# Sixteen adaLN tiles moved from the first attention into the first MLP, with set-up batches, stores and query evacuations in another order

## The chip, the cores and the metric

The kernel runs on the 8 NeuronCores of one Trainium2 chip. Every core runs the same program on its own tokens, and no core waits for another. The metric is device time in microseconds of the slowest core. A core has TensorE (PE), ScalarE (ACT), VectorE (DVE), GpSimd (POOL) and SyncE (SP). Each works through its own queue in program order and waits on semaphores. SP and POOL also start the DMA transfers.

## The reference

One inference step of a two-layer backbone. Per layer, cut to what matters here:

```
mod = silu(cond) @ w_ada + b_ada            # 6 vectors of 1024: sh1 sc1 g1 sh2 sc2 g2
h = rmsnorm(x) * (1 + sc1) + sh1
dq, dk, dv, gq, gk, gv, u, cq, ckv, kr = split(h @ w_in)
mix = concat(diff_attention, gqa, ssm_mixer(u), mla) @ w_out
x = x + g1 * mix
h = rmsnorm(x) * (1 + sc2) + sh2
x = x + g2 * (relu(h @ w1) ** 2) @ w2
```

The state-space mixer needs tables (decays, input, output and diagonal matrices) that are computed from its parameters before a layer's attention. New keys, values and states are outputs too.

## The kernel before

**Tiling.** A core holds 1536 tokens as three groups g of 512 columns, with the 1024 features as 8 chunks of 128 partitions. The conditioning product `w_ada` of a layer is 48 tiles of 128 output features. A tile is 8 matmuls with 2 moving columns and one DVE add. In layer 0 the first 16 tiles are made in the set-up.

**Set-up and input projection of layer 0.** DVE forms the normalised input per group (`dve_h`), PE computes u and V early (`pe_early`), ACT evacuates them (`act_early`), SP stores V to `ndgv` (`sp_early`); the staging buffers of V are written again only when the group before has been stored. Between these lie four batches j = 0..3 of table building: DVE products (`prod`), PE transposes and products (`tr`, `mm`), ACT copies of the transposes, DVE diagonal matrices (`mm`), POOL's own products (`prod`), and SP's three stores to `prm_dr` (`out`). All results of a batch sit in single buffers. So POOL's products, ACT's copies and DVE's diagonal matrices of batch j wait for store j-1, and PE's transposes of batch j for ACT's copies of batch j-1. After batch 3, POOL loads two more `win` tiles, clears the query buffer (`zero`, which needs store 3), and issues some 45 further loads and a clear of V. Then come the last four `win` tiles. `inproj_order` writes out the projection's steps for all engines: M is a tile's matmuls, RAW its copy to a staging buffer that SP stores (two buffers), T0 the rotary products, COMB the sum on PE, EV the copy into the query or key buffer.

**Attention.** `attention_orders` is a planner. It lists scores, exponentials and value products as the main stream and puts side work between them: the state-space steps, the `ada` tiles (least urgent) and the output weights `wo`. All side work on PE shares PSUM bank 7. A tile is loaded by POOL (`adai`) once the tile two before it has been multiplied (two buffers), and planned to land 6 us later. The first two, loaded ahead, are planned at 2 and 3 us. PE runs the written order and stops where a tile has not landed. Layer 0 has 48 tiles here (32 of its own, 16 of layer 1), layer 1 has 32.

**MLP.** Four quarters q of 48 slots: 24 W1 tiles and then 24 W2 tiles, 8 matmuls a slot, 192 slots a layer. POOL loads two W1 halves at slots 24, 72, 120 and two W2 halves at 48, 96, 144 (the W2 loads at 96 are first used at slot 120). In layer 0 the table batches of layer 1 run beside it at the slots of `BUILD_AT`; DVE does one piece of the oldest step begun per slot, and a `prod` has 12 pieces:

```
"zero": 146
BUILD_AT["prod", j] = 52 + 20 * j
BUILD_AT[x] = 64 + 20 * j + 2 * n     # tr 0, tr 1, mm 0, mm 1
```

Of the kernel before, what the change touches and what calls it, by code (L numbers as in the profile page):

```python
# [276 lines left out]
def attention_orders(ada):  # L277

    work = attention_work(ada)
    ended = {("prm", 0): 14.0, ("prm", 1): 16.0, ("tile", 0): 2.0, ("tile", 1): 3.0}  # L280
    left = {e: [x for x in work if work[x][0] == e] for e in ("pe", "act", "dve", "pool")}
# [8 lines left out]
    bank = None  # L290
# [80 lines left out]
def _emit(book):  # L371
# [353 lines left out]

    ADA = [[(0, n) for n in range(16, 48)] + [(1, n) for n in range(16)], [(1, n) for n in range(16, 48)]]

# [338 lines left out]

    def ev_on_dve(stage, t):
        return stage in ON_DVE or (stage == "EV" and t == "dq1")

# [25 lines left out]
    LASTM = [s for s in ORDER if s[0] == "M"][-1]  # L1095
    LASTV = [s for s in ORDER if s[0] in ("N", "CAST", "T", "T0", "UT") or ev_on_dve(s[0], s[1])][-1]
    LASTA = [s for s in ORDER if s[0] in ("SQ", "RAW", "R") or (s[0] in EVS and not ev_on_dve(s[0], s[1]) and not (s[1] == "gk" and s[2] == 2))][-1]

    def VOUT(l):
# [60 lines left out]
    def ev_key(l, stage, t, g):  # L1160
        return (v_in if ev_on_dve(stage, t) else a_in, (l, stage, t, g))

# [21 lines left out]
    def act_early(l, g, parts="uv"):  # L1184
        for i in range(2 if "u" in parts else 0):
            for w in sACT.new((pe_in, (l, "u", i, g)), *([(pe_ada, ADA[0][-1])] if l else [])):
                act.wait_ge(*w)
            act.copy(uT[:, i, :, 64 * g:64 * g + 64], bank((6 * g + i) % 4).rearrange("p (k s) -> p s k", s=8)).then_inc(
                *a_in.mark((l, "u", i, g)))
        for k in range(4 if "v" in parts else 0):  # L1190
            n = 4 * g + k
            kt = 4 + n
            ps = bank((6 * g + 2 + k) % 4)
            for w in sACT.new((pe_in, (l, "v", k, g)), *([(d_vst[k], (l, n - 4))] if g else [])):
                act.wait_ge(*w)
            act.copy(vst[k], ps[:, 0:384]).then_inc(*a_in.mark((l, "vs", k, g)))
            act.copy(V5[:, kt, 0:2, 0:3:2, :], ps[:, 0:256].rearrange("p (r a d) -> p r a d", r=2, a=2))
            act.copy(V5[:, kt, 2:4, 0:3:2, :], ps[:, 256:384].rearrange("p (r d) -> p r d", r=2).unsqueeze(2)
                     .to_broadcast([128, 2, 2, 64])).then_inc(*a_in.mark((l, "v", k, g)))
# [87 lines left out]
    def act_inproj(l):  # L1287
# [3 lines left out]
        for st, t, g in ORDER:  # L1291
# [14 lines left out]
            elif st == "R":  # L1306
# [8 lines left out]
                act.activation(out=ri[n % 2], in_=ri[n % 2], func=AF.Exp, scale=-0.5).then_inc(*a_in.mark((l, "R", t, g)))  # L1315
            elif st in EVS and not ev_on_dve(st, t):
                for w in sACT.new(ev_from(l, st, t, g), *(VOUT(l) if st in ("EVK20", "EVK31") else []),
                                  *([(g_sb, (l, "zero"))] if t in QUERIES else [])):
                    act.wait_ge(*w)
                for dst, src in ev_parts(st, t, g):  # L1320
                    ins = act.copy(dst, src)
                ins.then_inc(*a_in.mark((l, st, t, g)))

    def dve_inproj(l):
# [17 lines left out]
        for st, t, g in ORDER:  # L1342
# [49 lines left out]
            elif st == "T":  # L1392
                for w in sDVE.new((v_in, (l, "N", t, g))):
                    dve.wait_ge(*w)
                products(st, t, g, zi[ZNO[t, g] % 2], 2, 3)
            elif st in EVS and ev_on_dve(st, t):
                for w in sDVE.new(ev_from(l, st, t, g), *(VOUT(l) if st == "EVKR" else []),
                                  *([(g_sb, (l, "zero"))] if t in QUERIES else [])):
                    dve.wait_ge(*w)
                for dst, src in ev_parts(st, t, g):  # L1400
                    ins = dve.tensor_copy(dst, src)  # L1401
                ins.then_inc(*v_in.mark((l, st, t, g)))

    def sp_inproj(l):
        for st, t, g in ORDER:
            if st == "RAW":
# [3 lines left out]
                dst, src = (nkr_d[l, :, g, :], raw[n % 2][64:96, :]) if t == "kr" else (ndk_d[l, int(t[2]), :, g, :], raw[n % 2])  # L1410
                sp.dma_start(out=dst, in_=src).then_inc(*d_raw[n % 2].mark((l, n)))
            elif st == "N" and t in ("ckv", "gk"):
                n = ZNO[t, g]
# [538 lines left out]
    for j in range(4):  # L1952
        BUILD_AT["prod", j] = 52 + 20 * j
        for n, x in enumerate((("tr", j, 0), ("tr", j, 1), ("mm", j, 0), ("mm", j, 1))):
            BUILD_AT[x] = 64 + 20 * j + 2 * n

# [36 lines left out]
    def tensor_program():  # L1993
# [16 lines left out]
        for l in range(2):  # L2010
# [36 lines left out]
            for q in range(4):  # L2047
                for g in range(3):
                    for j in range(8):
# [3 lines left out]
                        for st in build_steps(l, q * 48 + g * 8 + j):  # L2053
                            pe_build(1, st)
                for g in range(3):
                    if q == 3 and g == 2:
                        for c in range(8):
                            pe_sum(*nxt, 0, c)
                    for f in range(8):
                        pe_w2_tile(l, q, g, f)  # L2060
                        for st in build_steps(l, q * 48 + 24 + g * 8 + f):
                            pe_build(1, st)
            for c in range(8):
                pe_sum(*nxt, 1, c)
# [90 lines left out]
    def vector_program():  # L2155
# [59 lines left out]
        for l in range(2):  # L2215
            if l == 0:
                dve_h("n1", 0, 0)
                built(0, "mm")
                built(1, "prod")
                dve_h("n1", 0, 1)  # L2220
            dve_h("n1", l, 2)
            if l == 0:
                built(1, "mm")
                for j in (2, 3):
                    built(j, "prod")
                    built(j, "mm")
            dve_inproj(l)
# [8 lines left out]
            dve_scale(l, 1)  # L2236
            if l == 0:
                dve_scale(1, 0)
            dve_oproj(l, 0)
# [4 lines left out]
            for q in range(4):  # L2244
                for g in range(3):
                    for j in range(8):
                        dve_w1_tile(l, q, g, j)
                        dve_piece(l, q * 48 + g * 8 + j)
                    if q == 0 and g == 0:
                        dve_h("n2", l, 2)  # L2250
                for g in range(3):
                    if q == 3 and g == 2:
                        if l == 0:
                            dve_h("n1", 1, 0)
                        else:
                            dve_fin(0)
                    for f in range(8):
                        dve_w2_tile(l, q, g, f)
                        dve_piece(l, q * 48 + 24 + g * 8 + f)
            if l == 0:  # L2260
# [6 lines left out]
    def gpsimd_program():  # L2267
# [14 lines left out]
        for l in range(2):  # L2282
# [8 lines left out]
            for op in ORDERS[l]["pool"]:  # L2291
                pool_aux(l, op)
            for w in sPOOL.new((pe_pv_c, (l, len(STEPS) - 1))):
                pool.wait_ge(*w)
            for n in range(4):
                pool_chunk(l, n)
            for s in range(192):
                if s % 48 == 24 and s < 144:
                    pool_chunk(l, 4 * (s // 48) + 4)
# [9 lines left out]
    def sync_program():  # L2309
# [14 lines left out]
        for l in range(2):  # L2324
            sp_early(l, 0)
            if l == 0:
                sp_build(0, ("out", 1))

            for w in sSP.new(h_done("n1", l, 2), *([(d_park, 2)] if l else [])):
                sp.wait_ge(*w)  # L2330
            sp.dma_start(out=rope, in_=rope_d).then_inc(*d_rope.mark(l))
            sp_early(l, 1)
            if l == 0:
                sp_build(0, ("out", 2))
            sp_early(l, 2)
            if l == 0:
                sp_build(0, ("out", 3))
            sp_attention(l)
# [220 lines left out]
```

## Time and profile before

| | us |
|---|---|
| profiled execution, device time | 1913.55 |
| its span, slowest core | 1912.5 |
| spans of the 8 cores | 1895.1 to 1912.5 |
| mean granted TensorE clock of the cores | 0.930 to 0.943 |
| timed runs | 1926.63, 1937.8, 1987.33 (median 1937.8) |

The span runs from the first to the last instruction of the slowest core, and 1.05 us lie around it. The stages of layer 0 on that core: set-up and projection to 277.66, attention to 593.97, output projection and MLP to about 1033. Layer 1 has the same attention from 1198.79 to 1495.11.

### The profile page before, as it was taken

What the parts mean: (1) busy time and instruction counts of PE and PEld (TensorE: products, weight loads), DVE (VectorE), ACT (ScalarE), POOL (GpSimd) and SP (SyncE); (2) the same over time, 40 slices, a digit from 0 to 9 for tenths busy, and PEclk for the clock granted to TensorE, in tenths of its full rate; (3) what the DMA queues carried; (4) which work ended last, traced back from release to release, by engine and by line L of the source; (5) the groups of instructions that cost most, each with busy time, mean ns of one, the idle gap of its engine ahead of it and who ended that gap; (6) DMA issues with size and microseconds to landing.
All of it is one profiled execution on the core that took longest, in us unless ns stands there. A gap on an engine that the chain in (4) does not pass through costs nothing.

```text
span 1912.5 us, 25490 instructions; the slowest of 8 cores (1895.1 to 1912.5 us)
## 1 busy us (share of the span) xinstructions
PE 1588.8 (83%) x7766; PEld 714.5 (37%) x7766; DVE 1069.2 (56%) x1965; ACT 880.4 (46%) x1263; POOL 510.9 (27%) x658
## 2 busy tenths in 40 slices
PE   1668668776887999999998777887788999999995
PEld 0343224333233344444443322334332444444442
DVE  6663658994453666565335257699734473242334
ACT  3635468776682432111124466787777431202123
POOL 4255505775111002232310310377710100000000
PEclk9878789998998999999999888899999999999997
DMA  9854614445427152323232840534531502223203
GB/s 172 224 143 115 81 37 85 106 88 84 102 66 147 36 111 45 67 48 86 67 87 105 178 92 0 113 82 91 86 90 45 118 15 45 55 45 78 45 1 132
DMA packets 91108, 163.14 MB, mean 85 GB/s; under 512 B 36336, under 2 KB 55408, under 8 KB 84704
## 3 DMA queue, kind: packets, MB, share of 16 engines
q0 software_dynamic: 37616, 76.11, 25.0%
q1 hardware_dynamic: 53360, 85.40, 13.8%
q8 instruction: 67, 1.10, 0.2%
q14 instruction: 65, 0.53, 0.1%
HBM read 195.55 MB, written 42.01 MB: 124 GB/s over the span
## 4 chain that ended last, share of the span: by engine, by line
PE 55%; DVE 17%; issue 9%; DMA 7%; POOL 5%; ACT 5%; SPq 0%; DVEq 0%; ACTq 0%; POOLq 0%
PE pp L1938 17%; PE pp L1914 16%; PE pp L1488 5%; PE pp L1509 4%; DMA Ur<-wada 4%; PE pp L1892 3%; DVE Qr L817 2%; PE pp L1597 2%; PE pp L1235 2%; DVE Xr L1698 2%; DVE Xr L1635 1%; DVE Xr L1619 1%; PE pp L633 1%; ACT Nr L627 1%; DVE Qr L1401 1%
## 5 line engine op out<-in xcount | busy, mean ns | idle before, releaser
L1522 ACT ACTIVATE Xr<-pp 128x1024 bf16<-128x1024 f32 x416 | 411.2, 1023 | 144.4 <-PE pp L1488 137.8
L1914 PE MATMUL pp<-Hr,Vr 128*128 128x512 bf16 x1536 | 341.5, 383 | 0.0
L1938 PE MATMUL pp<-Kr,Vr 128*128 128x512 bf16 x1536 | 338.0, 382 | 0.0
L1924 ACT ACTIVATE Vr<-pp 128x512 bf16<-128x512 f32 x192 | 114.3, 597 | 442.2 <-PE pp L1914 429.9
L1509 PE MATMUL pp<-Xr,Vr 128*128 128x512 bf16 (+1 forms) x896 | 262.2, 374 | 47.1 <-DVE Xr L1635 47.1
L1488 PE MATMUL pp<-Qr,Kr 128*128 128x512 bf16 (+1 forms) x896 | 258.2, 377 | 31.0 <-DVE Qr L1401 15.8
L1947 DVE SCALAR_TENSOR_TENSOR Xr<-pp,mod_sb,Xr 128x512 f32<-128x512 f32 x192 | 143.1, 750 | 161.7 <-PE pp L1938 160.8
L1914 PEld LDWEIGHTS pp<-Hr,Vr 128*128 128x128 bf16 x1536 | 151.1, 99 | 182.7 <-issue 6.0
L1938 PEld LDWEIGHTS pp<-Kr,Vr 128*128 128x128 bf16 x1536 | 150.8, 98 | 182.4 <-issue 4.7
L1930 DVE TENSOR_TENSOR Kr<-Vr 128x512 bf16<-128x512 bf16 x192 | 90.1, 477 | 192.9 <-ACT Vr L1924 192.8
L1235 PE MATMUL pp<-Hr,Xr 128*128 128x512 bf16 x480 | 130.7, 425 | 21.2 <-DVE Xr L1361 10.7
L1509 PEld LDWEIGHTS pp<-Xr,Vr 128*128 128x128 bf16 x896 | 88.1, 99 | 157.1 <-issue 77.2
L1488 PEld LDWEIGHTS pp<-Qr,Kr 128*128 128x128 bf16 x896 | 74.4, 99 | 150.0 <-issue 130.0
L627 ACT ACTIVATE Nr<-Xr 128x512 bf16<-128x512 f32 x96 | 56.3, 621 | 160.3 <-PE pp L633 141.0
L817 DVE TENSOR_TENSOR Qr<-Qr 128x512 f32<-128x512 f32 (+4 forms) x155 | 98.7, 661 | 10.8 <-ACT Qr L785 6.3
L672 DVE SCALAR_TENSOR_TENSOR Nr<-Xr,mod_sb,Nr 128x512 f32<-128x512 f32 x96 | 71.8, 766 | 58.0 <-ACT Nr L652 48.3
L1736 POOL DMA_DIRECT2D Ur<-wada x80 | 46.0, 575 | 207.3 <-PE pp L730 203.1
L1966 POOL DMA_DIRECT2D Vr<-w x16 | 8.7, 546 | 302.6 <-PE pp L1914 302.0
L1892 PE MATMUL pp<-Hr,Kr 128*128 128x512 bf16 x384 | 86.8, 388 | 1.0 <-DVE Xr L1901 0.6
L1235 PEld LDWEIGHTS pp<-Hr,Xr 128*128 128x128 bf16 x480 | 50.4, 107 | 90.7 <-issue 47.6
L1635 DVE COPY Xr<-pp 64x512 f32<-64x512 f32 x96 | 66.1, 688 | 1.3
L1968 POOL DMA_DIRECT2D Vr<-w x16 | 8.6, 541 | 207.2 <-PE pp L1938 206.0
(215 smaller groups left out, 2036.8 us busy)
## 6 DMA issues: line engine op xcount, KB each, us to landing
Vr<-w POOLq DMA_DIRECT2D x32, 1024.0 KB, 10.4
Ur<-wada POOLq DMA_DIRECT2D x80, 256.0 KB, 4.2
Xr<-xT SPq DMA_DIRECT2D x6, 2048.0 KB, 13.7
Xr<-prm_dr SPq DMA_DIRECT2D x16, 512.0 KB, 4.3
Xr<-tab_dr SPq DMA_DIRECT2D x16, 384.0 KB, 5.0
xpark<-Xr SPq DMA_DIRECT2D x3, 2048.0 KB, 6.5
Xr<-xpark SPq DMA_DIRECT2D x3, 2048.0 KB, 10.3
yT<-Xr SPq DMA_DIRECT2D x3, 2048.0 KB, 6.3
```

Source lines behind the costliest of these rows:

```text
L817: return chain(dve.tensor_tensor(out=out, in0=a, in1=b, op=op), key)
L1235: ins = pe.matmul(bank(b), lhsT=ring[n % RING][:, c, :], rhs=Ht[:, c, g * 512:(g + 1) * 512], start=(c == 0), stop=(c == 7))
L1488: ins = pe.matmul(PP[i % 2][:, at:at + n], lhsT=Kt[:, kt, kc], rhs=Qt[:, g, hs, qc], start=(at % 512 == 0), stop=True, skip_group_check=True)
L1509: ins = pe.matmul(bank(obank(u, e))[:, qc], lhsT=V4[:, vt, h["v"], 64 * e:64 * e + 128], rhs=pT[i % 3][:, at:at + n], start=(k == 0 and j ...
L1522: act.activation(out=pT[i % 3], in_=PP[i % 2][:, :], func=AF.Exp, scale=UNITS[u][1]["sc"]).then_inc(*a_ex.mark((l, i)))
L1635: dve.tensor_copy(Ob[u % 2][here, :], b[here, :]).then_inc(*v_un.mark((l, u, i)))
L1892: ins = pe.matmul(bank(b), lhsT=wo[f][:, c, :], rhs=Ht[:, c, g * 512:(g + 1) * 512], start=(c == 0), stop=(c == 7))
L1914: ins = pe.matmul(bank(b), lhsT=W1V[n % 4][:, c, m0:m0 + 128], rhs=Ht[:, c, g * 512:(g + 1) * 512], start=(c == 0), stop=(c == 7))
L1924: act.activation(out=rl[n % 4], in_=bank(PBANK["w1", l, q, g, j]), func=AF.Relu).then_inc(*a_rl.mark((l, q, g, j)))
L1930: dve.tensor_tensor(out=aT[:, j, g * 512:(g + 1) * 512], in0=rl[n % 4], in1=rl[n % 4], op=MUL).then_inc(*v_w1.mark((l, q, g, j)))
L1938: ins = pe.matmul(bank(b), lhsT=W2V[2 + j // 4][:, j % 4, f * 128:(f + 1) * 128], rhs=aT[:, j, g * 512:(g + 1) * 512], start=(j == 0), sto ...
L1947: dve.scalar_tensor_tensor(out=Xt[:, g, f, :], in0=bank(PBANK["w2", l, q, g, f]), scalar=mod[:, l, 40 + f, cd:cd + 1], in1=Xt[:, g, f, :], ...
```

## The change

In layer 0's attention the planner now places 32 tiles, and both layers' first two tiles are planned to land at 26 and 27 us in place of 2 and 3. The 16 tiles of layer 1 (sh1 and sc1) move to slots 10, 13, ..., 55 of the first MLP, in the same two buffers. Layer 1's build steps on PE move three slots. In the set-up of layer 0, DVE's products of batches 2 and 3 come earlier, the rope load goes ahead of store 1, store 2 behind the V stores of group 2 and store 3 behind the sixth raw-key store. In both layers three of the six evacuations of dq0 and dq1 are on DVE: (dq0, 1), (dq1, 0), (dq1, 2), where all three of dq1 were. Each call of `ev_on_dve` gets g as well (those hunks and the unchanged lines are cut).

```diff
-    ended = {("prm", 0): 14.0, ("prm", 1): 16.0, ("tile", 0): 2.0, ("tile", 1): 3.0}
+    ended = {("prm", 0): 14.0, ("prm", 1): 16.0, ("tile", 0): 26.0, ("tile", 1): 27.0}
...
-    ADA = [[(0, n) for n in range(16, 48)] + [(1, n) for n in range(16)], [(1, n) for n in range(16, 48)]]
+    ADA = [[(l, n) for n in range(16, 48)] for l in range(2)]
+
+    def ada_slot(n):
+        return 10 + 3 * n
+
+    def ada_at(l, slot):
+        return [n for n in range(16) if l == 0 and ada_slot(n) == slot]
+
+    def pe_ada_mlp(n):
+        for w in sPE.new((d_ada[n % 2], ("m", n)), *hold[7]):
+            pe.wait_ge(*w)
+        pe_ada_tile(lambda kc: adab[n % 2][:, kc, :], bank(7)[:, 0:2], True).then_inc(*pe_ada.mark((1, n)))
+        hold[7] = [(v_ada, (1, n))]
+
+    def dve_ada_mlp(n):
+        for w in sDVE.new((pe_ada, (1, n))):
+            dve.wait_ge(*w)
+        dve.tensor_scalar(mod[:, 1, n, :], bank(7)[:, 0:2], cols[:, 1, C_ADA + n:C_ADA + n + 1], None, op0=ADD).then_inc(
+            *v_ada.mark((1, n)))
+
+    def pool_ada_mlp(n):
+        for w in sPOOL.new((pe_ada, (1, n - 2) if n >= 2 else ADA[0][n - 2])):
+            pool.wait_ge(*w)
+        pool.dma_start(out=adab[n % 2], in_=wada_d[1, n]).then_inc(*d_ada[n % 2].mark(("m", n)))
...
-    def ev_on_dve(stage, t):
-        return stage in ON_DVE or (stage == "EV" and t == "dq1")
+    def ev_on_dve(stage, t, g):
+        return stage in ON_DVE or (stage == "EV" and (t, g) in (("dq0", 1), ("dq1", 0), ("dq1", 2)))
...
                 sp.dma_start(out=dst, in_=src).then_inc(*d_raw[n % 2].mark((l, n)))
+                if l == 0 and n == 5:
+                    sp_build(0, ("out", 3))
...
-            BUILD_AT[x] = 64 + 20 * j + 2 * n
+            BUILD_AT[x] = 67 + 20 * j + 2 * n
...
(tensor_program, after each W1 tile and each W2 tile; W1 shown)
                             pe_build(1, st)
+                        for n in ada_at(l, q * 48 + g * 8 + j):
+                            pe_ada_mlp(n)
...
(vector_program)
                 dve_h("n1", 0, 1)
+                built(2, "prod")
             dve_h("n1", l, 2)
             if l == 0:
                 built(1, "mm")
-                for j in (2, 3):
-                    built(j, "prod")
-                    built(j, "mm")
+                built(3, "prod")
+                built(2, "mm")
+                built(3, "mm")
...
-            if l == 0:
-                dve_scale(1, 0)
...
                         dve_w1_tile(l, q, g, j)
+                        for n in ada_at(l, q * 48 + g * 8 + j - 1):
+                            dve_ada_mlp(n)
...
                         if l == 0:
+                            for w in sDVE.new((v_ada, (1, 15))):
+                                dve.wait_ge(*w)
+                            dve_scale(1, 0)
                             dve_h("n1", 1, 0)
...
(gpsimd_program)
                 pool_aux(l, op)
+            if l == 0:
+                pool_ada_mlp(0)
+                pool_ada_mlp(1)
             for w in sPOOL.new((pe_pv_c, (l, len(STEPS) - 1))):
...
             for s in range(192):
+                for n in ada_at(l, s - 1):
+                    if n + 2 < 16:
+                        pool_ada_mlp(n + 2)
...
(sync_program)
             sp_early(l, 0)
-            if l == 0:
-                sp_build(0, ("out", 1))
...
             sp.dma_start(out=rope, in_=rope_d).then_inc(*d_rope.mark(l))
+            if l == 0:
+                sp_build(0, ("out", 1))
             sp_early(l, 1)
+            sp_early(l, 2)
             if l == 0:
                 sp_build(0, ("out", 2))
-            sp_early(l, 2)
-            if l == 0:
-                sp_build(0, ("out", 3))
             sp_attention(l)
```

## Rows read from the trace of the kernel before

**Rows 1.** The page, part 4: shares of the chain that ended last, by engine.

```profile
PE 55%; DVE 17%; issue 9%; DMA 7%; POOL 5%; ACT 5%; SPq 0%; DVEq 0%; ACTq 0%; POOLq 0%
```

**Rows 2.** Windows over both attentions: us, busy PE, PEld, DVE, ACT, POOL, clock, DMA share, GB/s.

```profile
277.66:593.97 316.31, 247.83 (x1454) 108.24 (x1455) 202.43 (x422) 231.92 (x266) 147.80 (x218) 0.95 0.46 90
1198.79:1495.11 296.32, 247.40 (x1327) 105.07 (x1328) 197.73 (x402) 229.51 (x262) 133.04 (x196) 0.95 0.37 82
```

**Rows 3.** The chain in order of time, 84 to 280 us: start, us, what.

```profile
107.93 12.91 DMA prm_dr<-Qr
...
135.19 3.48 DMA prm_dr<-Qr
...
171.72 10.36 POOL Qr L1055
...
215.43 6.68 DMA Xr<-win
```

**Rows 4.** Timeline of SP's queue, set-up: start, duration, line, transfer.

```profile
110.06 0.56 SPq L2331 DMA_DIRECT2D Xr<-rope  x1
```

**Rows 5.** Timeline of ACT, set-up; in brackets the idle time before and its releaser.

```profile
127.52 0.48 ACT L1196 COPY Kr<-pp 128x384 f32<-128x384 f32 x1 [18.87 <-DMA ndgv<-Kr]
...
162.93 0.59 ACT L1305 COPY Xr<-pp 128x512 f32<-128x512 f32 x1 [6.69 <-DMA ndk<-Xr]
```

**Rows 6.** Timeline of DVE, set-up and input projection of layer 0.

```profile
91.60 2.21 DVE L672 SCALAR_TENSOR_TENSOR Nr<-Xr,mod_sb,Nr 128x512 f32<-128x512 f32 x2 [11.08 <-ACT Nr L652]
...
106.92 7.89 DVE L817 TENSOR_TENSOR Qr<-Qr 128x512 f32<-128x512 f32 x11
...
127.98 10.25 DVE L817 TENSOR_TENSOR Qr<-Qr 128x512 f32<-128x512 f32 x11
...
268.56 8.42 DVE L1401 CAST Qr<-pp 32x512 bf16<-32x512 f32 x12
```

**Rows 7.** Timeline of POOL, set-up: the sixth win tile.

```profile
171.16 0.53 POOL L1427 DMA_DIRECT2D Xr<-win  x1 [13.30 <-PE pp L1235]
```

**Rows 8.** Timeline of PE, set-up: the first transposes of batch 3.

```profile
139.29 1.94 PE L998 MATMUL pp<-Qr 128*128 128x128 f32 x8 [14.07 <-DVE Qr L963]
```

**Rows 9.** Timeline of PE, attention of layer 0: three of the ada tiles.

```profile
291.78 0.34 PE L730 MATMUL pp<-csT_sb,Ur 128*128 128x2 bf16 x8 [1.52 <-DMA Ur<-wada]
...
492.10 0.35 PE L730 MATMUL pp<-csT_sb,Ur 128*128 128x2 bf16 x8 [6.18 <-DMA Ur<-wada]
...
557.74 0.34 PE L730 MATMUL pp<-csT_sb,Ur 128*128 128x2 bf16 x8
```

**Rows 10.** Line L730: PE's idle time for tiles, layer 0, then layer 1 (us, times).

```profile
  DMA Ur<-wada: 23.2, 7
...
  DMA Ur<-wada: 5.3, 2
```

**Rows 11.** Line L1736, layer 0: how long a tile's load takes.

```profile
DMA to landing us min/median/max: 3.4/4.3/13.4
```

**Rows 12.** Line L1867, layer 0's attention: the residual's reloads (durations in ns, first to last start).

```profile
L1867 SPq DMA_DIRECT2D Xr<-xT x3: 328/333/430, 479.2 to 591.3; - x3
```

**Rows 13.** PE's waits, 660 to 1030 us: us in total, times, longest.

```profile
PE pp L998 <- DVE Qr L963: 10.5, 4, 4.1
```

**Rows 14.** Timeline of POOL, first MLP: batch 2 begins, then the W2 loads.

```profile
837.11 1.06 POOL L1040 TENSOR_TENSOR Qr<-Qr 128x512 f32<-128x512 f32 x1 [22.16 <-DMA prm_dr<-Qr]
...
851.74 1.15 POOL L1968 DMA_DIRECT2D Vr<-w  x2 [1.11 <-issue]
```

**Rows 15.** Line L1968 in that window: landing of those two loads.

```profile
DMA to landing us min/median/max: 9.2/11.3/13.4
```

**Rows 16.** Timeline of PE, first MLP: W2 of quarter 2, from slot 120, and batch 3.

```profile
885.66 8.80 PE L1938 MATMUL pp<-Kr,Vr 128*128 128x512 bf16 x40
898.60 1.09 PE L998 MATMUL pp<-Qr 128*128 128x128 f32 x4 [4.14 <-DVE Qr L963]
899.48 5.72 PE L1938 MATMUL pp<-Kr,Vr 128*128 128x512 bf16 x16
```

More of the change, by code:

```diff
@@ L1095, in _emit @@
     LASTM = [s for s in ORDER if s[0] == "M"][-1]
-    LASTV = [s for s in ORDER if s[0] in ("N", "CAST", "T", "T0", "UT") or ev_on_dve(s[0], s[1])][-1]
-    LASTA = [s for s in ORDER if s[0] in ("SQ", "RAW", "R") or (s[0] in EVS and not ev_on_dve(s[0], s[1]) and not (s[1] == "gk" and s[2] == 2))][-1]
+    LASTV = [s for s in ORDER if s[0] in ("N", "CAST", "T", "T0", "UT") or ev_on_dve(*s)][-1]
+    LASTA = [s for s in ORDER if s[0] in ("SQ", "RAW", "R") or (s[0] in EVS and not ev_on_dve(*s) and not (s[1] == "gk" and s[2] == 2))][-1]
     def VOUT(l):
@@ L1160, in ev_key @@
     def ev_key(l, stage, t, g):
-        return (v_in if ev_on_dve(stage, t) else a_in, (l, stage, t, g))
+        return (v_in if ev_on_dve(stage, t, g) else a_in, (l, stage, t, g))
     def pe_early(l, g, parts="uv"):
@@ L1185, in act_early @@
         for i in range(2 if "u" in parts else 0):
-            for w in sACT.new((pe_in, (l, "u", i, g)), *([(pe_ada, ADA[0][-1])] if l else [])):
+            for w in sACT.new((pe_in, (l, "u", i, g)), *([(pe_ada, (1, 15))] if l else [])):
                 act.wait_ge(*w)
@@ L1315, in act_inproj @@
                 act.activation(out=ri[n % 2], in_=ri[n % 2], func=AF.Exp, scale=-0.5).then_inc(*a_in.mark((l, "R", t, g)))
-            elif st in EVS and not ev_on_dve(st, t):
+            elif st in EVS and not ev_on_dve(st, t, g):
                 for w in sACT.new(ev_from(l, st, t, g), *(VOUT(l) if st in ("EVK20", "EVK31") else []),
@@ L1395, in dve_inproj @@
                 products(st, t, g, zi[ZNO[t, g] % 2], 2, 3)
-            elif st in EVS and ev_on_dve(st, t):
+            elif st in EVS and ev_on_dve(st, t, g):
                 for w in sDVE.new(ev_from(l, st, t, g), *(VOUT(l) if st == "EVKR" else []),
@@ L2062, in tensor_program @@
                             pe_build(1, st)
+                        for n in ada_at(l, q * 48 + 24 + g * 8 + f):
+                            pe_ada_mlp(n)
             for c in range(8):
@@ L2258, in vector_program @@
                         dve_w2_tile(l, q, g, f)
+                        for n in ada_at(l, q * 48 + 24 + g * 8 + f - 1):
+                            dve_ada_mlp(n)
                         dve_piece(l, q * 48 + 24 + g * 8 + f)
```

## The prediction

> **What bounds the kernel now.** I read the page's shares of the chain first: PE holds 55% of it, DVE 17%, plain issue time 9%, DMA 7%, POOL and ACT 5% each [rows 1]. No engine is the bound throughout, so each stage is asked for itself. The windows over the two attentions come next: layer 0 takes 316.31 us and layer 1 takes 296.32, yet PE is busy for 247.83 and 247.40 [rows 2]. The 20 us between them are thus waiting, not the 16 extra tiles' work. In the set-up the chain runs through the parameter stores, the clearing of the query buffer and the last win tiles [rows 3]; there I read the queues one by one [rows 4 to 8]. For the tiles I took PE's waits and the landing times [rows 9 to 12], for the MLP PE's waits and POOL's queue [rows 13 to 16].
>
> **Set-up of layer 0.** What goes: DVE stands idle for 11.08 us before 91.60, where it waits for group 2's norm, while its eleven large products of a batch take 7.89 alone [rows 6]. Batch 2's twelve (12 x 0.72 = 8.6) fit in there. Batch 3's products then end near 115.6 (106.92 + 7.89 + the small one) where they ran until 138 before, and PE's transposes of batch 3 lose their 14.07 us of waiting for DVE [rows 8]. What is late next is POOL. Its products of batch 3 need store 2, which landed at 135.19 + 3.48 = 138.67 [rows 3], and it stood idle for 13.30 before the sixth win tile at 171.16 [rows 7], so it had finished them by 157.86. The clearing at 171.72 needs store 3 and cannot come before that either. If PE's 14.07 pass through whole, it starts near 158. From there on POOL's clearing (10.36), loads and win tiles set the rest and merely shift: **-14**.
>
> Stores on SP: V's second eviction on ACT waited 18.87 for the store of V, and the raw key copies 6.69 [rows 5]. With store 3 behind the sixth raw store SP no longer holds the raw stores up, but store 3 now waits for SP to come to it. Two issues of 0.56 each [rows 4] and a landing like store 2's 3.48 make 4.6, so the lower bound is -9. Store 1 took 12.91 with the rope issued 2 us behind it [rows 3, 4]; ahead of it, the rope may let it come nearer to 3.48 or push it back. I take nothing for this and keep -17 (some 3 us of the 9.4 won) in the range. Bounds: -9 to -17.
>
> One thing speaks against moving batch 2's products. Eleven took 7.89 alone and 10.25 beside POOL's own products [rows 6], and in the new place they run partly beside POOL's batch 1. By the rows 2.4 us of lengthening at most ends them at 91.5, still no later than group 2's start at 91.60, so I price it at nothing. The Trainium skill, SBUF — State Buffer, section "Who interferes with whom", says that a DVE instruction with two SBUF inputs and a GpSimd instruction that reads SBUF exclude each other, and that the loser stands still for the whole instruction. By that rule an overlap throughout would make group 2 some 2 us late and the whole sum about -17; the two rows agree in direction.
>
> **Query evacuations.** Twelve at DVE's end of the projection take 8.42, 0.70 each [rows 6]. Of those dq0's (g 1) can go earlier and dq1's (g 1) go to ACT, so that four of twelve leave the tail: 2.8 at most per layer, 2.5 taken, as ACT's pieces overlap. Twice: **-5** (0 if ACT is last there, -5.6 at best).
>
> **Attention.** Taking 16 tiles out of layer 0 makes its work layer 1's. By the two windows that is -20 [rows 2]; PE's waits for tiles, 23.2 against 5.3, tell nearly the same, 17.9 [rows 10]. But both plans also change: the first two tiles are planned 24 us later. The one early wait that this corrects is 1.52 [rows 9], and the shift does not remove loads, it moves the chain of loads back. With two buffers and six planned us a load, some six tiles leave the first 26 us and go to the end. There the output weights and the residual's reload, first issued at 479.2 [rows 12], share the DMA engines. A tile issued just before that kept PE waiting for 6.18 at 492.10 [rows 9], and after a wait of 4.14 in another place two slots (16 matmuls) took 5.72 where 40 took 8.80 [rows 16], so 5.72 - 3.52 = 2.2 more went with a wait. I charge layer 0 with 8.4 for one more such wait, and layer 1, where the plan is now the same, with half, 4, as I know it less (0 to 8). Sum: -20 + 8.4 + 4 - 1.5 = **-9**; bounds -21.5 (no new wait, first wait won) and -4 (8 in both, nothing won).
>
> **First MLP.** (a) The 16 tiles: 0.34 each at most [rows 9], PE busy, +5. (b) Their loads go through POOL's queue at every third slot. A slot is 8.80/5 = 1.76 us [rows 16]; a tile is issued two tiles ahead, so it has about six slots, 10.6 us. Landing is 4.3 in the median and 13.4 at most [rows 11]; a W load lands after 9.2 to 13.4 [rows 15], and a tile queued right behind one may share that. Two tiles fall there: (14 - 10.6) x 2 with rounding down for the second, +4 (0 to 8). The DVE add of a tile is hidden beside the slot's evacuation; bank 7 alternates with the build steps, which I price at nothing (a fraction of a slot, if the add is late). (c) Build steps three slots later: PE's four waits for DVE's products, 10.5 us [rows 13], go, with one 2.2 of slow slots: -12.7. (d) The same shift turns an order round. The second diagonal step of batch j stood at 70 + 20j, ahead of the products of batch j+1 at 72 + 20j; it now stands at 73 + 20j, behind them. DVE does one piece of the oldest step begun per slot, and products have twelve pieces, so the step ends some 14 slots later, 24.6 us. The store of batch j goes out as much later, and ACT's copies of batch j+1 wait for it: PE waits perhaps a slot each for three batches, 3 x 1.8 = +5.4 (0 to 9). (e) POOL's batch 2 waited for such a store until 837.11, and the W2 loads behind it in POOL's queue went out from 851.74 [rows 14]. The second of the two landed by 851.74 + 0.57 (half of 1.15) + 13.4 = 865.7 at worst, 20.0 ahead of the need at 885.66 [rows 15, 16]. With 24.6 taken from it, it is 4.6 late, and a 2.2 of slow slots behind it: +7 (0 to +10). Sum: 5 + 4 - 12.7 + 5.4 + 7 = **+9**; bounds -8 (5 - 12.7, all else at nothing) and +19. Layer 1's scale, moved into quarter 3, costs nothing beside 24 slots of W2.
>
> **Sum.** -14 - 5 - 9 + 9 = **-19**. The profiled execution of 1913.55 (span 1912.5 and 1.05 around it) becomes 1894.5. The two lower timed runs, 1926.63 and 1937.8, have the mean 1932.2, 1% above it; the third, 1987.33, stands 2.6% above both and I leave it out. Predicted: **1913**.
>
> **Rivals.** *B, the tiles meet nothing large.* The planner's new end leaves them ahead of the reload, and W2 keeps its slack because store j takes less than 14 slots more. Then -14 - 5 - 21.5 and +2 in the MLP (+9 without W2's 7): -38.5, **1894**. For it: the median landing of 4.3. Against it: the order of the steps is plain in the numbers of the slots. Chance 0.2. *C, the set-up and the attention give their lower bounds only,* because store 3 stands behind the raw stores and the plans' ends are loaded: -9 - 5 - 4 + 9 = -9, **1923**. The Trainium skill, DMA: Bandwidth & Descriptors, section "Queues, rings and completion order", has each DMA engine consume one queue's descriptors in ring order; by it store 1 starts behind the whole rope, which leans to this case, and no row before shows that order. Chance 0.2. *D, slower: every pair of MLP tiles lands like the one that took 13.4,* since W1 and W2 loads are in flight beside it. It decides from a landing of 10.6 on. Seven pairs at 13.4 + 0.6 of issue - 10.6 = 3.4 give 24, and seven times 2.2 of slow slots give 15: +39 in place of (b)'s +4, so -19 + 35 = +16, **1948**. The median of 4.3 speaks against it. Chance 0.05. *E, it doesn't do what it says:* first tiles planned late were hardly late (1.52), so the shift only reorders; this lies inside my forecast, whose attention term halves for it. The remaining 0.05 is mishap on both sides.
>
> **How the numbers follow.** The forecast has 0.5. The bounds of all terms add to -52 and +6; both ends at once are unlikely, so I reach from B with some room, -41, to C with some, +1. Against the two timed runs that is 1886 to 1938 with their own spread. 2%, 38 us, is about what a measurement of this kernel tells from no change. B alone straddles -38.5: half of its 0.2, and a little of the forecast's lower end, give 0.17 faster. D and mishaps reach +16 mostly: slower 0.03. The rest is 0.80.
>
> **What would show it.** Right: the clearing of the query buffer starts near 158, and attention begins some 16 us earlier; no 14 us wait of PE for batch 3; attention about 306 and 300 us with a tile wait of over 4 us behind the residual's reload; in the first MLP no PE waits for the products (L963 before), but waits of ACT or PE on the parameter store, POOL's batch 2 after 855, and PE idle for W2 near slot 120. Wrong: a clearing later than 163 (store 1 or 3 is then the late one), attention of layer 0 at or below 296, PE idle at slots 10 to 55 for tiles beyond 8 us, or DVE's diagonal steps ending before the next products, which would take (d) and (e) away and leave the MLP near -4.

## The result: slower by 1.2%, and the profile after

The changed kernel takes 1946.86 us in the median of ten runs (1941.11 to 1957.48), the kernel before 1925.12 in ten. The ratio is 1.0122, with a 95% interval of 1.0098 to 1.0146: some 23 us slower, where 19 us less were forecast (1913, in a range of 1886 to 1938). In some executions of these kernels the cores of one die show a lower granted clock and take longer; ratios and intervals are of the other executions, and of store3_early, whose trace fell on such an execution, only the undisturbed cores 4 to 7 are read. The profiled execution of the changed kernel took 1949.22, its slowest core (core 5) 1948.2.

I cut both traces of all eight cores into stages, each from its first matmul to the first of the next, and took the median of the eight cores:

| stage, us | before | after | difference | forecast |
|---|---|---|---|---|
| set-up and projection, layer 0 | 275.6 | 270.9 | -4.7 | -14 |
| attention, layer 0 | 313.8 | 315.8 | +2.0 | -15.6 |
| first MLP | 379.7 | 394.0 | +14.4 | +9 |
| attention, layer 1 | 296.8 | 314.5 | +17.8 | +1.5 |
| the four others | | | -1.2 | 0 |

(The forecast's -5 for the evacuations stands in the two attentions, where PE's wait for them lies.) The medians of one execution's stages add to +28, the timed runs give +23. Either way the large miss is in the attentions, and layer 1's is the plainest, since its work is the same in both kernels.

The windows over the two attentions of the changed kernel, columns as in [rows 2], on its slowest core:

```profile
274.45:591.77 317.32, 251.04 (x1327) 104.74 (x1328) 201.02 (x402) 228.82 (x262) 132.41 (x196) 0.93 0.36 76
1213.08:1530.44 317.36, 255.23 (x1326) 106.43 (x1327) 201.04 (x402) 229.26 (x262) 132.45 (x196) 0.92 0.36 77
```

Both now last 317. Layer 1's matmuls, as many as before, are busy for 255.23 where they were for 247.40 [rows 2]: 7.8 more, at a mean granted clock of 0.92 instead of 0.95. In the median of the eight cores it is less, 251.3 against 247.0. The rest is waiting. PE's waits in layer 0's attention, then in layer 1's (line, releaser, us in total, times, longest):

```profile
PE pp L753 <- DMA Ur<-wada: 17.7, 2, 15.5
...
PE pp L1513 <- DVE Qr L1424: 4.5, 1, 4.5
```

```profile
PE pp L753 <- DMA Ur<-wada: 15.6, 2, 9.2
```

Layer 1's waits for tiles went from 5.3 to 15.6 [rows 10]; in the median of the cores from 4.6 to 15.1. These 10.3 and the 7.8 of slower matmuls make 18, and the wait for the last evacuation, 7.9 before and 4.5 now, takes 3.4 off; the stage is 21 longer. Some of what is left is PE's waiting for DVE's state-space steps, 2.2 before and 6.4 now in the median. Layer 0 has 16 tiles fewer and still two waits, one of 15.5 us. The timelines of POOL and SP show what was in flight, first POOL, then SP (start, duration, line, transfer):

```profile
455.73 1.60 POOL L1831 DMA_DIRECT2D Kr<-wout  x3 [1.81 <-PE pp L1513]
457.89 1.05 POOL L1831 DMA_DIRECT2D Kr<-wout  x2 [0.57 <-issue]
458.93 0.55 POOL L1761 DMA_DIRECT2D Ur<-wada  x1
459.45 1.61 POOL L1831 DMA_DIRECT2D Kr<-wout  x3
461.01 0.58 POOL L1761 DMA_DIRECT2D Ur<-wada  x1
```

```profile
460.74 0.52 SPq L1892 DMA_DIRECT2D Xr<-xT  x1
```

Two tiles go out among the eight output weights, and the residual's reload within 6 us of all of them. In the kernel before, POOL's timeline has the last output weight at 460.33, and the reload follows at 479.2 [rows 12]:

```profile
451.79 3.23 POOL L1806 DMA_DIRECT2D Kr<-wout  x6 [1.80 <-issue]
...
460.33 0.57 POOL L1806 DMA_DIRECT2D Kr<-wout  x1
```

On all eight cores and in both layers the reload followed the last output weight by 15 to 21 us, and in the changed kernel the two go out within 2 us of each other. The reload waits for the state-space mixer's last output; in layer 0 it now goes out 186 us into the attention in the median, where it was 202. So the late tiles did not only move back themselves. In the first 40 us of layer 0's attention PE now multiplies two tiles where it multiplied seven, the state-space outputs begin at 30 us where they began at 37 (slowest cores), and the reload that hangs on these came forward, into the output weights. In layer 1 seven tiles are loaded behind the first output weight, where four were.

The chain of that stretch gives the second tile's flight, line L1761 the least, median and longest flight in this attention, and windows the share of the DMA engines (0.56, then 0.99, then 0.50) and the clock (1.00, 0.77, 0.77):

```profile
461.01 25.26 DMA Ur<-wada
```

```profile
DMA to landing us min/median/max: 3.4/3.9/25.3
```

```profile
440.00:456.00 16.00, 13.51 (x88) 5.60 (x87) 5.59 (x13) 14.55 (x18) 8.26 (x11) 1.00 0.56 74
456.00:481.00 25.00, 7.02 (x57) 3.52 (x56) 8.17 (x17) 7.06 (x8) 6.27 (x11) 0.77 0.99 205
481.00:500.00 19.00, 16.81 (x72) 5.81 (x71) 3.88 (x8) 11.43 (x13) 2.98 (x4) 0.77 0.50 79
```

PE's timeline at the end of the wait: pairs of matmuls take 0.96 to 1.06 until 489.9, then 0.60 again. The wait of 15.54 is for the first of the two tiles; the second costs 2.2 more.

```profile
480.45 0.35 PE L753 MATMUL pp<-csT_sb,Ur 128*128 128x2 bf16 x8 [15.54 <-DMA Ur<-wada]
480.67 1.01 PE L1513 MATMUL pp<-Qr,Kr 128*128 128x512 bf16 x2
...
489.93 0.60 PE L1513 MATMUL pp<-Qr,Kr 128*128 128x512 bf16 x2
```

The set-up, which answers to [rows 3] and [rows 7]: the chain's three stores, then SP's raw stores and store 3 behind them, then POOL's sixth win tile and the clearing.

```profile
108.45 12.95 DMA prm_dr<-Qr
...
135.01 6.94 DMA prm_dr<-Qr
...
163.84 5.79 DMA prm_dr<-Qr
```

```profile
143.67 18.98 SPq L1434 DMA_DIRECT2D ndk<-Xr  x6
162.85 0.38 SPq L800 DMA_DIRECT2D prm_dr<-Qr  x1
```

```profile
162.06 0.53 POOL L1452 DMA_DIRECT2D Xr<-win  x1 [6.34 <-PE pp L1258]
169.93 10.35 POOL L1078 MEMSET Qr<- 128x12288 f32 x1 [7.33 <-DMA prm_dr<-Qr]
```

The sixth win tile goes out 9 us earlier than before, but the clearing only 1.8, because it now waits 7.33 for store 3, which stands in SP's queue until the sixth raw store has gone. (These rows are of the slowest core of each trace.) On all eight cores the clearing now starts 0.3 us behind store 3's landing; before, store 3 had landed 13 to 18 us ahead of it.

PE's waits in the first MLP, which answer to [rows 13], and POOL's batch 2 with the W2 loads behind it, which answer to [rows 14]:

```profile
PE pp L753 <- DMA Ur<-wada: 11.1, 2, 6.5
PE pp L1021 <- ACT Qr L826: 5.4, 3, 2.1
PE pp L753 <- DVE mod_sb L743: 4.2, 2, 3.8
PE pp L1963 <- DMA Vr<-w: 3.3, 1, 3.3
```

```profile
879.14 1.06 POOL L1063 TENSOR_TENSOR Qr<-Qr 128x512 f32<-128x512 f32 x1 [30.47 <-DMA prm_dr<-Qr]
...
892.26 1.15 POOL L1993 DMA_DIRECT2D Vr<-w  x2 [0.60 <-POOL Qr L1072]
```

The products' 10.5 us are gone and 24 us of four other waits stand in their place. Counted from the start of the MLP (648.10 before, 643.62 after), batch 2 began at 189 and now begins at 235.5.

### The profile page after: what moved, and what is told of

It reads as the page before. It is cut to its first block, busy times and chain, and to the rows that moved or that the text cites. A ratio compares the mean times of both kernels' runs of the same rounds, so it can differ in the third digit from the quotient of the medians.

```text
span 1948.2 us, 25515 instructions; the slowest of 8 cores (1914.8 to 1948.2 us)
## 1 busy us (share of the span) xinstructions
PE 1605.4 (82%) x7766; PEld 712.8 (37%) x7766; DVE 1067.4 (55%) x1965; ACT 879.1 (45%) x1263; POOL 503.3 (26%) x658
## 4 chain that ended last, share of the span: by engine, by line
PE 54%; DVE 18%; DMA 9%; issue 8%; ACT 5%; POOL 5%; SPq 0%; DVEq 0%; ACTq 0%; POOLq 0%
PE pp L1963 16%; PE pp L1939 15%; PE pp L1513 5%; PE pp L1534 5%; PE pp L1917 4%; DMA Ur<-wada 4%; PE pp L1622 2%; PE pp L1258 2%; DVE Xr L1723 2%; DVE Xr L1644 2%; DMA prm_dr<-Qr 2%; DVE Qr L840 2%; DVE Xr L1660 1%; PE pp L633 1%; ACT Nr L627 1%
## 5 line engine op out<-in xcount | busy, mean ns | idle before, releaser
L1939 PE MATMUL pp<-Hr,Vr 128*128 128x512 bf16 x1536 | 346.2, 386 | 0.0
L1534 PE MATMUL pp<-Xr,Vr 128*128 128x512 bf16 (+1 forms) x896 | 267.1, 380 | 44.1 <-DVE Xr L1660 44.1
L1513 PE MATMUL pp<-Qr,Kr 128*128 128x512 bf16 (+1 forms) x896 | 261.4, 381 | 24.8 <-ACT Xr L1547 13.7
L1955 DVE TENSOR_TENSOR Kr<-Vr 128x512 bf16<-128x512 bf16 x192 | 83.5, 441 | 208.0 <-ACT Vr L1949 208.0
L1258 PE MATMUL pp<-Hr,Xr 128*128 128x512 bf16 x480 | 134.9, 435 | 31.3 <-DVE Xr L1384 10.9
L840 DVE TENSOR_TENSOR Qr<-Qr 128x512 f32<-128x512 f32 (+4 forms) x155 | 89.7, 602 | 11.4 <-ACT Qr L808 6.7
L753 PE MATMUL pp<-csT_sb,Ur 128*128 128x2 bf16 x640 | 27.3, 164 | 64.7 <-DMA Ur<-wada 44.3
L1776 POOL TENSOR_TENSOR Xr<-Xr 128x384 f32<-128x384 f32 x32 | 35.6, 1112 | 167.2 <-DVE Xr L1711 167.0
L1991 POOL DMA_DIRECT2D Vr<-w x16 | 8.7, 545 | 201.9 <-PE pp L1939 201.3
## 6 DMA issues: line engine op xcount, KB each, us to landing
Xr<-xT SPq DMA_DIRECT2D x6, 2048.0 KB, 13.4
```

The lines of the kernel that those rows point to most:

```text
L840: return chain(dve.tensor_tensor(out=out, in0=a, in1=b, op=op), key)
L1258: ins = pe.matmul(bank(b), lhsT=ring[n % RING][:, c, :], rhs=Ht[:, c, g * 512:(g + 1) * 512], start=(c == 0), stop=(c == 7))
L1513: ins = pe.matmul(PP[i % 2][:, at:at + n], lhsT=Kt[:, kt, kc], rhs=Qt[:, g, hs, qc], start=(at % 512 == 0), stop=True, skip_group_check=True)
L1534: ins = pe.matmul(bank(obank(u, e))[:, qc], lhsT=V4[:, vt, h["v"], 64 * e:64 * e + 128], rhs=pT[i % 3][:, at:at + n], start=(k == 0 and j ...
L1939: ins = pe.matmul(bank(b), lhsT=W1V[n % 4][:, c, m0:m0 + 128], rhs=Ht[:, c, g * 512:(g + 1) * 512], start=(c == 0), stop=(c == 7))
L1955: dve.tensor_tensor(out=aT[:, j, g * 512:(g + 1) * 512], in0=rl[n % 4], in1=rl[n % 4], op=MUL).then_inc(*v_w1.mark((l, q, g, j)))
```

## The experiments

Each ratio is against runs of the kernel before on the same chip. Stage times are medians of the eight cores.

**The plan's two landing times, undone and alone.**

```diff
(plan_back, in the changed kernel)
-("tile", 0): 26.0, ("tile", 1): 27.0
+("tile", 0): 2.0, ("tile", 1): 3.0
(plan_alone, in the kernel before)
-("tile", 0): 2.0, ("tile", 1): 3.0
+("tile", 0): 26.0, ("tile", 1): 27.0
```

> The changed kernel with one thing undone: the first two tiles are planned to land at 2 and 3 us again. Theory 1 (the planned lateness moves the last tile loads behind the output weights and the residual's reload, and that alone stretches both attentions): attention of layer 0 falls from 316 to about 294 and of layer 1 from 314 to about 293, no tile wait above 6 us there; the kernel is some 40 us faster than the changed one, 0.991 of the kernel before. Rival (the evacuations on ACT, or the set of tiles, stretch the attentions): layer 1 stays above 308 and the ratio stays near 1.012.

> The kernel before with only the planned landing of the first two tiles at 26 and 27 us. Theory 1: layer 1's attention goes from 295 to about 316, layer 0's, with 48 tiles, from 311 to 325 or more, ratio about 1.018. Rival (the other parts stretch the attentions): both stay within 4 us of before, ratio 1.00.

plan_back: 0.9941 (0.9909 to 0.9973). The attentions take 294.3 and 295.4, which is 21.5 and 19.1 less than in the changed kernel, as theory 1 has it; the whole is 1.8% under the changed kernel's ratio. One tile wait of 7.4 is over the 6 that it allowed. plan_alone: 1.0154 (1.0099 to 1.0209). Layer 1's attention, with nothing else changed, goes from 296.8 to 317.2, layer 0's from 313.8 to 323.0, less there than the 14 expected. PE's tile waits in layer 1 of plan_alone, and in layer 0 and then layer 1 of plan_back:

```profile
PE pp L730 <- DMA Ur<-wada: 16.4, 2, 11.3
```

```profile
PE pp L753 <- DMA Ur<-wada: 8.5, 3, 7.4
```

```profile
PE pp L753 <- DMA Ur<-wada: 5.5, 3, 4.5
```

So two numbers of a plan cost 19 to 21 us in a layer with 32 tiles, and 9 in layer 0 with its 48. The rival falls. The reload follows the output weights by 15 us or more again in plan_back, and stands beside them in plan_alone.

**What the late tile stands behind.**

```diff
(wo_behind, in the changed kernel's planner)
-put(("wo", f), "pool", 0.6, [("score", LAST_LATENT)], 3)
+put(("wo", f), "pool", 0.6, [("score", LAST_LATENT), ("ada", ada - 1)], 3)
(reload_behind, in the changed kernel, first reload on SP)
-for w in sSP.new((g_ax, (l, "yg", 7))):
+for w in sSP.new((g_ax, (l, "yg", 7)), (v_ada, ADA[l][-1])):
```

> The changed kernel (first tiles planned at 26 and 27 us) with the loads of the output weights planned behind the layer's last conditioning tile. Theory 1a (the late tile stands behind the 2 MB of output weights in POOL's own DMA queue): no tile wait above 6 us in either attention, both fall from 316 and 314 to 300 or less, ratio about 0.995. Rival 1b (the residual's reload on SP's queue is what slows the tile): a tile wait of 8 us or more stays and the attentions stay above 310.

> The changed kernel with the first third of the residual's reload issued only after the layer's last conditioning tile. Theory 1a: the tile wait stays above 8 us and the attentions above 310, ratio about 1.010. Rival 1b: tile waits under 6 us, attentions at 300 or less, ratio about 0.995. If both loads share the fault, each of these two runs gives back about half, 305 to 308.

wo_behind: 1.0036 (1.0009 to 1.0064), attentions 304.1 and 303.5. reload_behind: 1.0090 (1.0059 to 1.0120), attentions 311.4 and 307.3. PE's tile waits in layer 0, first wo_behind, then reload_behind:

```profile
PE pp L753 <- DMA Ur<-wada: 5.8, 1, 5.8
```

```profile
PE pp L753 <- DMA Ur<-wada: 11.2, 2, 9.5
```

Neither theory gets all it asked for (300 or less). Each load that is taken out of the stretch helps, the output weights by 11.7 and 11.0 us, the reload by 4.4 and 7.2: the tile waits for what fills the DMA engines together, on its own queue and on SP's. No run takes both out of the changed kernel.

**The first MLP.** Both kernels also have the plan of plan_back, so they are read against its 396.3.

```diff
(mlp_slots)
-return 10 + 3 * n
+return (10, 16, 18, 20, 22, 24, 27, 36, 38, 41, 43, 45, 47, 49, 52, 60)[n]
(build_65)
-BUILD_AT[x] = 67 + 20 * j + 2 * n
+BUILD_AT[x] = 65 + 20 * j + 2 * n
```

> The changed kernel with the tiles planned at 2 and 3 us again (as in plan_back) and the sixteen MLP tiles at slots 10, 16, 18, 20, 22, 24, 27, 36, 38, 41, 43, 45, 47, 49, 52, 60, so that none is needed soon after a W load and the second one not before DVE has added the first. Theory 3 (in the MLP the tiles cost PE the wait for DVE's first addition, 3.8, and the waits behind two W loads, about 10, more than their matmuls): PE's waits in that line fall from about 14 to under 4, the first MLP from 396 to about 384, ratio 0.988. Rival (the tiles' loads slow the W loads wherever they stand): the waits move to W1 or W2, first MLP above 392, ratio 0.994.

> The tiles planned at 2 and 3 us again and layer 1's build steps on PE at 65 + 20j in place of 67 + 20j, so that the second diagonal step (71 + 20j) stands ahead of the next products (72 + 20j) once more. Theory 4 (the turned order delays the stores): PE's waits for ACT's copies (5.4) and the late W2 load (3 to 5 us) go, PE's waits for DVE's products come back at some 4 us in place of 10.5; first MLP 396 to about 389, ratio 0.990. Rival (the stores are late for another reason): W2 wait and ACT waits stay, first MLP above 395.

mlp_slots: 0.9870 (0.9823 to 0.9917), first MLP 380.7. build_65: 0.9914 (0.9887 to 0.9942), first MLP 386.3. PE's waits there, first mlp_slots, then build_65:

```profile
PE pp L1021 <- ACT Qr L826: 5.4, 3, 2.1
PE pp L1963 <- DMA Vr<-w: 2.3, 1, 2.3
...
PE pp L753 <- DVE mod_sb L743: 0.9, 1, 0.9
```

```profile
PE pp L753 <- DMA Ur<-wada: 7.9, 2, 6.2
PE pp L1021 <- DVE Qr L986: 4.7, 3, 2.3
PE pp L753 <- DVE mod_sb L743: 4.2, 2, 3.8
```

The two cures are independent, as theories 3 and 4 say: other slots take away the tile waits and leave ACT's and W2's, the old order of the build steps takes away ACT's and W2's and leaves the tiles'. The rivals fall; in mlp_slots PE waits for no W1 load and 2.3 for a W2 load, no more than in the changed kernel.

**The set-up.**

setup_alone has the changed kernel's hunks of the set-up (`built`, `sp_build` and the rope, as in the diff above) in the kernel before.

```diff
(store3_early, in the changed kernel)
-if l == 0 and n == 5:
+if l == 0 and n == 1:
     sp_build(0, ("out", 3))
(rope_late, in store3_early)
-for w in sSP.new(h_done("n1", l, 2), *([(d_park, 2)] if l else [])):
-    sp.wait_ge(*w)
-sp.dma_start(out=rope, in_=rope_d).then_inc(*d_rope.mark(l))
 if l == 0:
     sp_build(0, ("out", 1))
-sp_early(l, 1)
+    sp_early(l, 1)
+for w in sSP.new(h_done("n1", l, 2), *([(d_park, 2)] if l else [(d_bout, (0, 1, 2))])):
+    sp.wait_ge(*w)
+sp.dma_start(out=rope, in_=rope_d).then_inc(*d_rope.mark(l))
+if l:
+    sp_early(l, 1)
```

> The kernel before with only the set-up's new order (DVE's products, rope, the three stores). Theory 2 (store 3, held in SP's queue behind the sixth raw store, now sets the clearing of the query buffer): the clearing starts at 166 to 170 on most cores where it was 167 to 172.5, attention starts 3 to 7 us earlier (270 to 274 in the median where it was 276.6), ratio 0.997. Rival (the prediction's 14 us are there and something later in the change takes them back): clearing near 158, attention starts near 263, ratio 0.993.

> The changed kernel with store 3 behind the second raw store in place of the sixth. Theory 2: store 3 goes out when POOL's products of batch 3 are done, near 154 in place of 162, the clearing starts near 163 (behind the sixth win tile) and attention starts 6 to 7 us earlier than in the changed kernel, at about 265 in the median; ratio to the kernel before 1.009. Rival (SP held by store 3 delays the raw stores and with them the sixth win tile): the sixth win tile goes out 5 us or more later, clearing again near 168, ratio unchanged at 1.012.

> store3_early (the changed kernel with store 3 behind the second raw store) with the rope load not ahead of store 1 but behind store 1's landing and the V stores of group 1. Theory 2b (the 2 MB of rope is what makes store 1 and V's stores land late, ahead of it as well as behind it): store 1 lands in about 4 us where it took 13 on the slowest core, POOL's batch 2 and store 2 come 6 to 9 us earlier, the clearing starts near 153 where store3_early had 161, attention at about 261 where it had 267; ratio 1.008. Rival (store 1's chain is held by something else, or rope now comes too late for the rotary products): clearing later than 158 or attention not before 266.

setup_alone: 0.9972 (0.9948 to 0.9995), attention starts at 271.5 where it started at 275.6; theory 2 holds, and the clearing starts 0.3 us behind store 3's landing on all eight cores, between 159.8 and 169.2 where 166 to 170 were expected on most. store3_early: on cores 4 to 7 attention starts at 266.7, where it starts at 271.5 in the changed kernel. On core 5, SP's store 3 and POOL's sixth win tile and clearing:

```profile
152.07 0.38 SPq L800 DMA_DIRECT2D prm_dr<-Qr  x1
```

```profile
158.79 0.53 POOL L1452 DMA_DIRECT2D Xr<-win  x1 [5.58 <-PE pp L1258]
160.54 10.34 POOL L1078 MEMSET Qr<- 128x12288 f32 x1 [1.22 <-DMA prm_dr<-Qr]
```

Store 3 goes out 11 us earlier than on that core of the changed kernel, and the wait for it shrinks from 7.33 to 1.22. The ratio of store3_early, 1.0166 (1.0103 to 1.0230), does not show the 5 us; it overlaps the changed kernel's, so for the whole time this part stays unproven. rope_late: 1.0151 (1.0104 to 1.0197), attention at 266.2, not 261. Theory 2b falls. SP's timeline in rope_late has the last part of store 1 and then the rope, and POOL's has batch 2, which waits for that store's landing:

```profile
107.82 0.49 SPq L802 DMA_DIRECT2D prm_dr<-Qr  x1
...
118.94 0.34 SPq L2373 DMA_DIRECT2D Xr<-rope  x1
```

```profile
119.01 1.06 POOL L1063 TENSOR_TENSOR Qr<-Qr 128x512 f32<-128x512 f32 x1 [9.81 <-DMA prm_dr<-Qr]
```

With no rope in flight store 1 still takes 11 us. In the median of the eight cores its last part takes 10.9 before, with the rope behind it, 13.5 in the changed kernel, with the rope ahead, and 11.5 here. Over all traces these medians run from 12.6 to 13.9 with the rope ahead, from 10.7 to 12.3 with it behind, and are 10.1 and 11.5 with it late: the rope ahead costs some 2 us, not the 9 that theory 2b gave it. What makes up the rest (the four win tiles, which POOL loads from about the same moment, the V stores right behind it, or the store's own shape) no run tests. The traces do not settle it: the two quickest landings are on cores where the four began 5.3 us ahead of the store (core 4 before, 6.73) and 2.4 us behind it (core 0 of the changed kernel, 6.18), but with the same 2.4 it took 12.2 on core 5 of wo_behind.

**The evacuations alone.**

```diff
(evac_alone, in the kernel before, with its six callers)
-stage == "EV" and t == "dq1"
+stage == "EV" and (t, g) in (("dq0", 1), ("dq1", 0), ("dq1", 2))
```

> The kernel before with only the other choice of query evacuations. Theory 5 (the term of the sum): PE's wait for DVE's last evacuation at the start of each attention falls from 7.9 to about 4.5, the two attentions together 5 to 7 us shorter, ratio 0.997. Rival (ACT, which takes three more, starts its exponentials as much later): the wait moves to ACT, attentions within 2 us of before, ratio 1.000.

0.9965 (0.9942 to 0.9988), 2 to 11 us. PE's wait at the start of the attentions falls from 7.9 to 4.5 in both; in layer 0:

```profile
PE pp L1488 <- DVE Qr L1401: 4.5, 1, 4.5
```

The attentions of the one profiled execution take 313.9 and 296.2 where they took 313.8 and 296.8, not the 5 to 7 us less that theory 5 gave, so the ratio alone carries the verdict, and where the gain lies is not shown.

**Put together.** best_a has the plan of plan_back, the slots of mlp_slots, the build steps of build_65 and store3_early; best_b adds rope_late and wo_behind.

> The changed kernel with the tiles planned at 2 and 3 us, the MLP slots of mlp_slots, the build steps of build_65 and store 3 of store3_early. If the four theories' parts add: set-up 267, attentions 294 each, first MLP 375 or less, other stages as before, slowest core about 1878; ratio 0.980. If they share a wait (the late W2 load is cured by either of two): 0.985.

> best_a with the rope of rope_late and the output weights of wo_behind. If rope and the output weights each cost what theories 2b and 1a say: attention starts at 261 and no tile waits above 3 us, attentions 290 each, ratio 0.973. If not: the ratio of best_a.

best_a: 0.9808 (0.9770 to 0.9847), 1881.5 us; the parts add (set-up 266.9, first MLP 374.1, attentions 297.4 and 296.9, 3 over the 294 expected). best_b: 0.9697 (0.9660 to 0.9734), 1858.1 us, 3% under the kernel before. Its set-up takes 265.1, so rope_late gave 2 us at most again; the further gain is in the attentions, 286.5 in both, where no core has a tile wait over 2 us. Windows over its attentions and its first MLP:

```profile
265.94:554.08 288.14, 243.64 (x1326) 103.53 (x1327) 198.07 (x402) 229.21 (x262) 133.74 (x196) 0.97 0.40 84
1149.82:1439.98 290.16, 246.96 (x1326) 105.28 (x1327) 198.46 (x402) 229.41 (x262) 133.11 (x196) 0.96 0.39 84
605.96:979.87 373.91, 365.36 (x1841) 173.56 (x1841) 211.30 (x386) 82.81 (x135) 88.31 (x88) 0.99 0.40 81
```

## Why the prediction was wrong

**The failed step is the attention's charge for the planned lateness.** The prediction saw that the shift moves no load away but moves the chain of loads behind the output weights and the reload, and it saw it for both layers. It then charged 8.4 for layer 0 and 4 for layer 1, taking one more wait like the 6.18 of [rows 9]. Measured are 21.5 and 19.1 (plan_back against the changed kernel). Of these, in the medians of the eight cores, PE's waits for tiles are 10.4 and 9.9, and the same matmuls are busy for 7.3 and 6.7 more. Three things were wrong in the charge. It left the reload where [rows 12] had it, at 479.2, and the same plan brought it forward into the output weights. The flight it reckoned with was that of the rows before, 13.4 at most [rows 11], whose tiles met a part of this; with all eight output weights, the other tile and the reload in one stretch, the DMA engines at 0.99, it was 25.3. And the clock's price was taken as 2.2 from one wait of 4; behind waits of 9 to 16 on the slowest core it is some 7 a layer. The 20 us won by taking out 16 tiles was real: plan_back's layer 0 takes 19.5 less than before, evacuations included. The shift gave all of it back, and layer 1 paid the same with nothing to set against it.

**Set-up, -14 against -4.7.** The cap at 157.86 did not come to bear. (It was read loosely, too: 157.86 is the end of the fifth win tile's issue, and POOL's products had ended at 151.4.) Three things stood before it. Store 3 in its new place cost 7.33 of waiting where 4.6 were allowed for; I counted its issue and landing and not that it must wait for the raw copies themselves, whose six stores take SP from 143.67 to 162.65. Store 2 came no earlier, 135.01 in the profile after against 135.19 [rows 3], since it hangs on store 1's 13 us and POOL's batch 2, which DVE's earlier products don't touch; it landed at 142, so POOL's batch 3 started later than before, at 142.09 against 138.81. And the rope ahead of store 1, for which nothing was taken, made that store some 2 us slower in the median. Core 0 shows that the -14 was there to be had: store 1 took 6.18 there, store 3 went out at 151.2, the clearing began at 158.7 and attention at 261.4, 14 us under the median before. The bound of -9 was too good for the median core. The price of nothing for the products' new place was right: in the profile after, DVE's eleven took 7.88 and it then waited 1.82 more for group 2:

```profile
80.65 7.88 DVE L840 TENSOR_TENSOR Qr<-Qr 128x512 f32<-128x512 f32 x11
...
91.82 2.73 DVE L672 SCALAR_TENSOR_TENSOR Nr<-Xr,mod_sb,Nr 128x512 f32<-128x512 f32 x2 [1.82 <-ACT Nr L652]
```

The Trainium skill, SBUF — State Buffer, "Who interferes with whom", had offered a rival price; POOL began batch 1 at 88.38 on that core, when the eleven were all but done, so no run here tests the rule at this place.

**First MLP, +9 against +14.4, within its bounds.** The turned order of the build steps did what the working said: batch 2 began 46 us later into the MLP. PE's waits for tiles (11.1 + 4.2) and the three slots and fourteen pieces reckoned (17 x 1.76 = 30) make 45, an estimate from these rows. ACT's copies cost the 5.4 forecast, the W2 load 3.3 where 5 were forecast, and build_65 takes both away. The tiles were under-priced: 11.1 of waits behind the W1 and W2 loads against 4, and 4.2 that the prediction denied. It called DVE's addition hidden; but bank 7 stays taken until that addition, and DVE's is queued behind the normalisation of group 2. That the sum came near is in part luck: the tiles cost 11 more than priced, the W2 load and its clock 4 less.

**Evacuations, -5:** PE waits 3.4 less in each layer, over the 2.8 that the prediction had as the most, and the ratio gives 2 to 11 us; the stages of the profile show 1 us at most. The sign is right, the size stays open.

**The rivals.** D gave 1948, near the time measured, by a mechanism that did not happen: two tiles of the MLP were late, not seven pairs, and the time it put there was lost in the attentions. C leaned on store 1 starting behind the rope. The Trainium skill, DMA: Bandwidth & Descriptors, "Queues, rings and completion order", has descriptors of one queue taken in order on each DMA engine. The medians of store 1 agree with that in direction (13.5 behind the rope, 10.9 ahead of it, 11.5 without it), but the order makes some 2 us of them and not the landing as a whole. E named what was wrong with the change and gave it no cost of its own: a wait of 1.52 was planned away at the cost of 20.

## What to carry to other kernels

A planner's due time moves more than the wait it corrects: ask where the work that it displaces goes, what is already in flight there, and which other loads come forward with the work that takes its place, in every layer that uses the plan. A transfer with two buffers of slack is priced by the load on the DMA engines in its new place, so add what will be in flight together, and don't take the worst landing of a quieter place as the bound. A store that is moved behind other steps of its queue waits for the data of those steps, not only for their issue.

## What the runs showed of the hardware

In layer 0's attention of the changed kernel the quickest load of a tile landed after 3.4 us, and one took 25.3 with the DMA engines at 0.99 and 205 GB/s, with nine loads just ahead of it in POOL's queue and the reload on SP's. After PE's wait of 15.5 us the granted clock of the next 19 us was 0.77 in the mean: pairs of matmuls took up to 1.06 instead of 0.59 for 9 us, the lower of the clock's two levels (1.2 and 2.4 GHz), which is worth some 4 us on top of the wait (an estimate from these rows). Between plan_back and the changed kernel, 10 us more of waiting for tiles in an attention went with 7 us more of busy PE for the same matmuls. Store 1 of the set-up took 10.9 us to land with the rope behind it, 13.5 with the rope ahead and 11.5 without it (medians of eight cores, from 6.18 to 14.4 on single ones); store 3, of the same size, took 5.79 on the slowest core of the changed kernel.
